# The attention output product in three passes, with its weight parts made in the attention loop

**Profiler page.** How to read it: one execution, slowest core, us unless ns; L and a number is a source line. 1 busy time by engine, 2 the same in 40 slices (tenths; PEclk the granted TensorE clock), 3 DMA queues, 4 the chain that set the end, 5 groups by cost and what they waited for, 6 DMA issues and landing times.

```text
span 1546.9 us, 19770 instructions
## 1 busy us (share of the span) xinstructions
PE 1511.1 (98%) x6985; PEld 1198.9 (78%) x6985; DVE 1154.9 (75%) x1018; ACT 960.8 (62%) x976; POOL 57.3 (4%) x83
## 2 busy tenths in 40 slices
PE   7999999999998899999999999999999999999998
PEld 6866578888776557888888888888888888888886
DVE  1077445555666737889889888888888888888997
ACT  4323244444534526778778778778778778777774
POOL 2000100000111001000000000000000000000100
PEclk9999999999999999999999999999999999999999
DMA  9832155538565218999999999999999999999994
GB/s 364 285 110 95 39 193 184 197 136 201 195 226 207 93 56 290 381 376 364 394 383 353 395 381 359 396 392 352 394 391 355 393 389 353 394 388 355 398 392 179
DMA packets 213025, 455.55 MB, mean 294 GB/s; under 512 B 9857, under 2 KB 36522, under 8 KB 212970
## 3 DMA queue, kind: packets, MB, share of 16 engines
q1 hardware_dynamic: 206624, 441.48, 78.6%
q0 software_dynamic: 3536, 12.96, 2.1%
q10 hardware_dynamic: 2810, 0.40, 0.1%
HBM read 434.89 MB, written 19.92 MB: 294 GB/s over the span
## 4 chain that ended last, share of the span: by engine, by line
PE 94%; DVE 3%; POOL 1%; issue 1%; ACT 0%; DMA 0%; DVEq 0%; POOLq 0%; ACTq 0%
PE bank L2228 59%; PE bank L1833 8%; PE bank L1850 4%; PE bank L1727 4%; PE bank L1760 4%; PE bank L1919 2%; PE bank L2095 2%; PE bank L1749 2%; PE bank L1783 2%; PE bank L2248 2%; PE bank L1989 1%; PE bank L1953 1%; PE bank L2064 1%; DVE small L1427 1%; PE bank L2037 1%; POOL small L572 1%
## 5 line engine op out<-in xcount | busy, mean ns | idle before, releaser
L1586 DVE TENSOR_TENSOR w_lo<-ring,w_hi 128x2048 fp32r<-128x2048 f32 x333 | 756.2, 2290 | 104.7 <-ACT w_hi L978 104.0
L978 ACT ACTIVATE w_hi<-ring 128x2048 fp32r<-128x2048 f32 x333 | 638.0, 1921 | 168.7 <-PE bank L2228 168.4
L2228 PE MATMUL bank<-w_hi,x_hi 128*128 128x512 f32 x896 | 244.3, 394 | 0.6 <-DVE x_lo L1594 0.6
L2228 PE MATMUL bank<-w_hi,x_lo 128*128 128x512 f32 x896 | 240.0, 390 | 0.0
L2228 PE MATMUL bank<-w_lo,x_hi 128*128 128x512 f32 x896 | 239.7, 389 | 0.0
L2228 PEld LDWEIGHTS bank<-w_hi,x_lo 128*128 128x128 f32 x896 | 168.2, 188 | 35.9
L2228 PEld LDWEIGHTS bank<-w_lo,x_hi 128*128 128x128 f32 x896 | 168.2, 188 | 35.1
L2228 PEld LDWEIGHTS bank<-w_hi,x_hi 128*128 128x128 f32 x896 | 164.6, 188 | 32.2 <-issue 0.8
L1151 DVE TENSOR_TENSOR ring_lo<-ring,f_whi 128x1024 fp32r<-128x1024 f32 x66 | 80.6, 1225 | 87.0 <-ACT f_whi L768 87.0
L2228 PE MATMUL bank<-w_hi,t_hi 128*128 128x512 f32 x448 | 122.6, 395 | 0.0
L2228 PE MATMUL bank<-w_hi,t_lo 128*128 128x512 f32 x448 | 121.1, 392 | 0.0
(11 more groups left out here) (296 smaller groups left out, 1552.0 us busy)
## 6 DMA issues: line engine op xcount, KB each, us to landing
ring<-in_moe_w_gu SPq DMA_DIRECT2D x224, 1024.0 KB, 8.0
ring<-in_moe_w_down SPq DMA_DIRECT2D x112, 1024.0 KB, 8.0
ring<-in_ffn_w_gu SPq DMA_DIRECT2D x22, 1024.0 KB, 6.5
ring<-in_hgrn_w_in SPq DMA_DIRECT2D x16, 1024.0 KB, 15.2
ring<-in_ffn_w_down SPq DMA_DIRECT2D x10, 1024.0 KB, 6.9
x_rows<-arena SPq DMA_DIRECT2D x2, 4096.0 KB, 20.1
ring<-in_kv_w SPq DMA_DIRECT2D x6, 1024.0 KB, 6.2
ring<-in_hgrn_w_out SPq DMA_DIRECT2D x4, 1024.0 KB, 11.2
```

The source lines that it names most:

```text
L978: act.activation(w_hi[s % PARTS][:, :], raw[:, s % RAWS, :], ACT.Copy).then_inc(hi_ready, 1)
L1586: dve.tensor_tensor(w_lo[s % PARTS][:, :], raw[:, s % RAWS, :], w_hi[s % PARTS][:, :].bitcast(F32), ALU.subtract).then_inc(lo_ready, 1)
L2228: last = mm(out_, x_[k], w[:, k, 512 * b:512 * b + 512], start=start and k == 0 and n == 0, stop=stop and k == HALF // width - 1 and n == 2)
```

**Timings so far.**

- median of 3 runs: 1549.96 us
- the profiled execution's own time: 1548.52 us
- its span: 1546.9 us
- busy in the span: TensorE, VectorE, ScalarE: 1511.1, 1154.9, 960.8 us
- granted TensorE clock, mean: 0.994 of full
- TensorE busy in 500-510, 510-520, 520-530, 530-540 us: 9.83, 8.18, 9.43, 8.13 us
- VectorE busy in the same stretches: 7.46, 9.27, 8.37, 6.94 us
- ScalarE busy in the same stretches: 5.38, 5.74, 5.11, 5.21 us
- last turn of the attention loop ends: 543.79 us
- first matmul of the experts begins: 588.54 us

**Reference program.**

```python
def nsa_mixer(xn, w_in, w_out, q_norm, kc, vc, ks, vs, kw, vw):
    ...
        return gb[..., 0:1] * o_c + gb[..., 1:2] * o_s + gb[..., 2:3] * o_w

    o = lax.map(block, (q_blocks, g_blocks, jnp.arange(n_qb)))
    o = jnp.moveaxis(o, 0, 1).reshape(B, S, B_HEADS * dh)
    return o @ w_out

    ...
            h = h + nsa_mixer(xn, nsa_w_in[j], nsa_w_out[j], nsa_q_norm[j], kc, vc, ks, vs, kw, vw)
        xn = rms_norm(h, norm_ffn[layer])
        if layer % 2 == 0:
            h = h + swiglu(xn, ffn_w_gu[layer // 2], ffn_w_down[layer // 2])
        else:
            h = h + moe_swiglu(xn, moe_router[layer // 2], moe_w_gu[layer // 2], moe_w_down[layer // 2])
```

**Change tried.** The output product is now made of three passes: `heads_copied` writes the rounded heads to `f_xlo` (the place of `xT`), a new `heads_low` on VectorE writes the rest into `xs`, and `out_half` runs high x high, high x low weight and low x high weight. The two weights of the product are split in eight quarters of 128 x 1024, one in each of the units 2 to 9: a copy by ScalarE and a subtraction by VectorE. The high parts of the first six lie where the experts' first high parts go, so those are now made later (`part_early`), and the low parts after them.

```diff
--- before.py
+++ after.py
@@ -63,6 +63,7 @@
 QUART, F_PARTS = ITEM // 4, 3
 N_QUART = 4 * N_GU + FF // P
 N_PLACE = ((6, 0), (6, 2), (0, 0), (0, 2), (1, 0), (1, 2), (6, 0))
+N_OUT_AT = 4 * (N_KV + N_Q)
 N_PLACE_FREE = (2, 2, 4, 4, 6, 6, 4)
 
 KV_BANK = (4, 5, 6, 7, 0, 1)
@@ -315,8 +316,8 @@
         cs_ps, cs_shift, cs_exp, cs_taken, cp_ready, cpT_ps, cpT_ready = (
             sem(n) for n in ("cs_ps", "cs_shift", "cs_exp", "cs_taken", "cp_ready", "cpT_ps", "cpT_ready"))
         cs_out, csT_ps, heads_ps = sem("cs_out"), sem("csT_ps"), sem("heads_ps")
-        s_ps, max_ready, p_ready, n_ready, pT_ps, pT_dve, pT_act, av_ps, heads_ok = (
-            sem(n) for n in ("s_ps", "max_ready", "p_ready", "n_ready", "pT_ps", "pT_dve", "pT_act", "av_ps", "heads_ok"))
+        s_ps, max_ready, p_ready, n_ready, pT_ps, pT_dve, pT_act, av_ps, heads_ok, heads_lo = (
+            sem(n) for n in ("s_ps", "max_ready", "p_ready", "n_ready", "pT_ps", "pT_dve", "pT_act", "av_ps", "heads_ok", "heads_lo"))
         lg_ps, lg_shift, lg_exp, sel_ready, rank_ps, route_ready = (
             sem(n) for n in ("lg_ps", "lg_shift", "lg_exp", "sel_ready", "rank_ps", "route_ready"))
         raw_full = [sem(f"raw_full{n}") for n in range(RAWS)]
@@ -399,6 +400,9 @@
 
         def n_high(s):
 
+            if s >= N_OUT_AT:
+                d, a = divmod(s - N_OUT_AT, 2)
+                return w_hi[d][:, QUART * a:QUART * a + QUART] if d < 3 else n_arena[2 + a][:, :]
             if s < 6:
                 return (n_arena[0:2] + f_whi[0:2] + n_arena[2:4])[s][:, :]
             i, a = N_PLACE[s // 2 - 3]
@@ -407,6 +411,8 @@
 
         def n_free(s):
 
+            if s >= N_OUT_AT:
+                return (q_ps, 4) if s < N_OUT_AT + 6 else (csT_ps, 2)
             if s < 2:
                 return hT_ps, N_GU
             if s < 4:
@@ -414,6 +420,10 @@
             if s < 6:
                 return res_ps, 8
             return kv_ps, N_PLACE_FREE[s // 2 - 3]
+
+        def heads_rest(tb):
+
+            return f_xhi.rearrange("p k t -> p (k t)")[:, D * tb:D * tb + D].rearrange("p (k t) -> p k t", k=KD)
 
         def left(i):
 
@@ -923,7 +933,7 @@
             def heads_copied(tb, g):
 
                 act.wait_ge(heads_ps, NG * tb + g + 1)
-                act.activation(xT[:, 2 * g:2 * g + 2, P * tb:P * tb + P],
+                act.activation(f_xlo[:, 2 * g:2 * g + 2, P * tb:P * tb + P],
                                heads_bank(g).rearrange("p (k t) -> p k t", k=2), ACT.Copy).then_inc(heads_ok, 1)
 
             q_square(0)
@@ -947,11 +957,15 @@
                     heads_copied(0, u - 1)
                 if u in (7, 9, 11):
                     heads_copied(1, (u - 7) // 2)
-            for s in range(PARTS):
-                act.wait_ge(q_ps, 4)
+                if 2 <= u < 10:
+                    weight_high(N_OUT_AT + u - 2)
+            heads_copied(1, NG - 1)
+
+            def part_early(s, count):
+
+                act.wait_ge(res_ps, count)
                 act.wait_ge(raw_full[s], 16)
                 act.activation(w_hi[s][:, :], raw[:, s, :], ACT.Copy).then_inc(hi_ready, 1)
-            heads_copied(1, NG - 1)
 
             def turned_gained(tb, b, k0, count):
 
@@ -965,7 +979,10 @@
             squared(3, 0, 10)
             turned_gained(0, 3, 4, 2)
             turned_gained(1, 0, 0, 3)
+            part_early(0, 11)
             squared(3, 1, 12)
+            part_early(1, 11)
+            part_early(2, 12)
             act.wait_ge(lg_shift, 1)
             act.activation(m_wt[:, 1, :], m_wt[:, 1, :], ACT.Exp).then_inc(lg_exp, 1)
 
@@ -1445,6 +1462,13 @@
                 dve.tensor_tensor(p3, p3, small[:, st + 16:st + 16 + n].unsqueeze(2).broadcast_to([P, n, w]),
                                   ALU.mult).then_inc(n_ready, 1)
 
+            def heads_low(tb, g):
+
+                dve.wait_ge(heads_ok, NG * tb + g + 1)
+                dve.tensor_tensor(heads_rest(tb)[:, 2 * g:2 * g + 2, :], heads_bank(g).rearrange("p (k t) -> p k t", k=2),
+                                  f_xlo[:, 2 * g:2 * g + 2, P * tb:P * tb + P].bitcast(F32),
+                                  ALU.subtract).then_inc(heads_lo, 1)
+
             def turned_copied(u):
 
                 dve.wait_ge(pT_ps, u + 1)
@@ -1502,6 +1526,12 @@
             query_normed(3)
             turned_copied(1)
             for u in range(2, UNITS):
+                if u <= NG:
+                    heads_low(0, u - 2)
+                if u == NG + 1:
+                    heads_low(0, NG - 1)
+                if u in (8, 10):
+                    heads_low(1, (u - 8) // 2)
                 normalized(u)
                 if u == 2:
                     query_turned(3)
@@ -1518,6 +1548,10 @@
                     compressed_shifted(1)
                 if u == 5:
                     compressed_probs(1)
+                if u < 10:
+                    weight_low(N_OUT_AT + u - 2)
+            heads_low(1, NG - 2)
+            heads_low(1, NG - 1)
             dve.memset(sel_b[:, TB * NE:], 0.0)
             added(0)
             added(1)
@@ -1525,7 +1559,6 @@
             added(2)
             turned_gained(0, 2, 0, 4, 1)
             rest_early(0, 11)
-            rest_early(1, 11)
             added(3)
             turned_gained(1, 1, 4, 2, 4)
             turned_gained(1, 2, 6, 2, 5)
@@ -1562,7 +1595,7 @@
             step(dve.tensor_tensor(m_two, m_one, m_lg.unsqueeze(1).broadcast_to(two), ALU.mult))
             step(dve.tensor_reduce(m_wt, m_two, AX.X, ALU.add))
             dve.tensor_tensor(m_wt[:, 1, :], m_wt[:, 1, :], m_wt[:, 0, :], ALU.subtract).then_inc(lg_shift, 1)
-            rest_early(2, 12)
+            rest_early(1, 11)
 
             dve.tensor_reduce(small[:, S_L + 4:S_L + 5], bank[:, 5, 16:24], AX.X, ALU.max).then_inc(route_ready, 2)
             dve.wait_ge(route_ready, 2)
@@ -1656,6 +1689,8 @@
                 if q:
                     split_to(PARTS, E0)
                 gathered(0, E0)
+                if not q:
+                    rest_early(2, 12)
                 gathered(1, E0, 6)
                 splits[0] = PARTS
                 with dve.Fori(0, NE - 1) as e:
@@ -2055,7 +2090,7 @@
                 tb, g, br = unit(u)
                 copied(u)
                 if br != 1 and NG * tb + g >= 2:
-                    pe.wait_ge(heads_ok, NG * tb + g - 1)
+                    pe.wait_ge(heads_lo, NG * tb + g - 1)
                 for x in range(2):
                     for par in range(2):
                         dst = heads_bank(g)[DH * par:DH * par + DH, :]
@@ -2087,14 +2122,23 @@
                     if k == KD - 1:
                         last.then_inc(lg_ps, 1)
 
-            def out_half(j, ks=range(KD)):
+            def out_half(j, halves=(0, 1)):
 
                 tb, c = divmod(j, 2)
-                arrived(I_OUT + c)
-                for k in ks:
-                    last = mm(bank[:, OUT_BANK[j], :], xT[:, k, P * tb:P * tb + P], cols(I_OUT + c)[:, k, :],
-                              start=k == 0, stop=k == KD - 1)
-                    if k == KD - 1:
+                for a in halves:
+                    s = N_OUT_AT + 4 * c + 2 * a
+                    pe.wait_ge(q_hi, N_QUART + s + 2)
+                    wh, wl = halves_of_item(s)
+                    for kind in range(3):
+                        if kind == 1:
+                            pe.wait_ge(q_lo, N_QUART + s + 2)
+                        if kind == 2:
+                            pe.wait_ge(heads_lo, NG * (tb + 1))
+                        for k in range(4 * a, 4 * a + 4):
+                            x_ = heads_rest(tb)[:, k, :] if kind == 2 else f_xlo[:, k, P * tb:P * tb + P]
+                            last = mm(bank[:, OUT_BANK[j], :], x_, (wl if kind == 1 else wh)[k % 4],
+                                      start=k == 0 and kind == 0, stop=k == KD - 1 and kind == 2)
+                    if a:
                         last.then_inc(res_ps, 1)
 
             pe.wait_ge(kT_ready, 3)
@@ -2174,10 +2218,10 @@
             pe.wait_ge(h_ready, 10)
             turn_rows(0, 2, 0, 4)
             turn_rows(0, 3, 4, 4)
-            out_half(3, range(0, 4))
+            out_half(3, (0,))
             pe.wait_ge(h_ready, 11)
             turn_rows(1, 0, 0, 4)
-            out_half(3, range(4, 8))
+            out_half(3, (1,))
             pe.wait_ge(wr_in, 64)
             pe.wait_ge(n3_dve, 1)
             pe.wait_ge(n3_act, 1)
```

**Forecast.** VectorE and TensorE in turn were taken to lead the attention loop, TensorE alone the output product. 1550.0 - 3.5 (tail) + 9.5 (loop) = 1556.0, taken as 1555.3 us toward the other side's 1548.5; range 1549.3 to 1559.0.

**Effect.** The kernel now needs 0.69% more time.

The changed kernel takes 1558.88 us (median of 4 runs, 1558.15 to 1560.48) against 1549.67 us for the kernel before (4 runs), 9.2 us more: ratio 1.0069, 95% interval 1.0057 to 1.0081 (the two medians alone give 1.0059, inside the interval). The profiled span is 1557.2 us against 1546.9, the mean granted TensorE clock 0.990 against 0.994.

The account below looks back on a forecast made before the run.

Parts of the forecast that it names:

- The product: Output product: 96 new matmuls at 0.228 us each take 21.9 us against 27.7 us, 5.8 us less.
- Behind the loop, product and all: Tail after the attention loop: shorter product, later expert parts and earlier routing together gain 3.5 us.
- The last residual addition: Tail: it ends about 28.1 us after the attention loop's last turn, against 31.1 in the kernel before.
- the last of the three low parts: Tail: the third low part, between the two gathered halves, gives back about 0.6 us of the gain.
- The loop: Attention loop: VectorE's waits and later normalization add 1 to 1.5 us in eight units, about 9.5 us, an estimate.
- Both halves of the mechanism: Attention loop: VectorE idles 0.5 to 0.9 us before most subtractions for ScalarE's copy; normalization releasing the next turn comes later.
- The step that failed: Attention loop: unit-by-unit sum of 1 to 1.5 us in eight units, partly inside waits for TensorE, about 9.5 us.
- The other side: Attention loop: subtractions fall into VectorE's waits for the scores, loop grows by 2 us only, kernel takes 1548.5 us.

Follow-up runs that it names:

- the loop's part alone: Changed kernel's loop copies and subtractions kept, output product one full-precision pass, experts' first parts made as in the kernel before: 1563.79 us, ratio 1.0106 to the kernel before.

**Why the prediction was right in direction and short in size.**

The forecast was 5.3 us more (1555.3 us after 1549.96), and 9.2 us more were measured. It was a sum of 3.5 us gained behind the attention loop, 9.5 us lost in it, and 0.7 us off for the case that the loop hardly grew.

**The cause.** The change makes the kernel 9.2 us slower because eight subtractions of 1.23 us on VectorE were put into the attention loop, where VectorE and TensorE lead in turn. The loop works through 12 units; in each, TensorE turns the shares once VectorE has normalized them. Against the kernel before, run beside each: without these subtractions (the middle pass reading the high parts again) the kernel took 3.1 us less (1545.1 us); with each of them one unit later 4.0 us more (1552.3); with each in the unit in which ScalarE makes its copy 9.2 us more, 8.4 when measured again (1558.9 and 1557.6). So some 7 us come with their work and 4 to 5 us with VectorE standing for ScalarE's copy. Both include what the longer waits did to TensorE's clock.

**The product: 5.8 us less.** Right. 96 matmuls took 0.23 us each, and the pieces 5.48, 11.21 and twice 2.8 us, 22.2 us in place of 27.7: 5.5 us less.

**Behind the loop, product and all: 3.5 us gained.** Near. The last residual addition was forecast at 28.1 us behind the last turn and came at 28.2, held by the late copy and subtraction of the experts' first part. From the product's start to the first expert matmul there were 40.5 us (41.6 in a second profile) where 44.9 stood, and the last of the three low parts, made between the two halves of the gathered rows, then held TensorE for 0.2 us, not 0.6. By the medians the gain is larger, 6 to 7 us: with the same loop but the old product and the old place of the experts' first parts the kernel took 15.5 us more than the kernel before, against 9.2 and 8.4. Compared at the same mean clock, an estimate, it is 4.7 us.

**The loop: 9.5 us lost.** Both halves of the mechanism were seen: the waits in front of the subtractions were forecast at 0.5 to 0.9 us each and were 0.69 to 1.10 in six units, 5.5 us together, and taking them away gave 5.2 us (4.4 against the second measurement). The size was too small: the loop to the product's start grew by 13.0 us in the profile of the changed kernel, and by 14.3 us in that of the kernel with the loop's part alone.

**The step that failed** is this term of the sum, 9.5 us for a loop that cost 13 to 14. It followed the loop unit by unit and counted a longer wait of TensorE only as a wait; it has no term for TensorE's clock, and it gives no reason for leaving it out. The clock did change. The mean granted clock was 0.987 to 0.992 in all eight executions of the changed kernel, and 0.993 to 0.996 in 22 of 23 executions of the kernel before. In the changed kernel's profile the turn of unit 5 began after 2.23 us of waiting and took 1.97 us where 1.09 was usual; the same befell the stretches behind waits of 1.76 and 2.71 us in units 8 and 10.

Two estimates size it. The first is from the profiles. Taking for each step of the loop the shortest found among the profiles of the changed kernel and of two kernels that filled TensorE's waits with matmuls whose results nobody reads gives 65.0 us from normalization 1 to the product at full clock; the kernel before, less the 2.9 us by which its units 2 and 3 exceed those of the kernel without subtractions, gives 55.0. The difference is 10.0 us, near the forecast 9.5. The changed kernel's profile had 70.9 and the kernel before's 57.9, so half clock cost 5.9 us in one and 2.9 in the other: 3.0 us more. Then 10.0 + 3.0 - 4.4, with 1.7 us of other differences between two single profiles, is the 10.3 us between the spans. The second is from the times of 60 executions, which within each kernel rise by 1.0 us for each 0.001 of mean clock that is missing: at the same mean clock the changed kernel is 5.4 us above the kernel before (8.4 by the medians), and the kernel with the loop's part alone 10.1 us (15.5 by the medians). So both put the loop near 10 us without the clock, and the clock's share of the change at some 3 us.

This share is estimated and not shown by an experiment. The two kernels with filled waits raised the clock in the late units of the profiled execution, but they were no faster against the kernel before beside them (9.0 and 9.8 us above it): the filling held some units up, and the second left one of the waits in question open.

**The other side**, subtractions falling into VectorE's waits for the scores with the loop growing by 2 us only, at 1548.5 us: refuted. It drew the forecast 0.7 us below the sum for nothing. With each subtraction one unit later, its copy long made, the loop was still 8.6 us longer than before in the profile, and without the subtractions the kernel took another 7.1 us less. Some of the 9.8 us of work did fall into VectorE's idle times, more of it at the same mean clock, where those 7.1 us are an estimated 3.1.

One thing in the pages of the Trainium skill bears on the price. Its page "VectorE: DVE Perf Modes", section "The TRN2 errata — SBUF-src ops pay a fixed extra latency per instruction", gives (N + 151) / 0.96 ns for an fp32 tensor_tensor addition. For the 1024 elements of these subtractions that makes 1.224 us, an estimate, and the traces agree within 1% with means of 1.215 to 1.226 us.

**What to carry to other kernels.**

Before side work goes into a pipelined loop, ask two things of each engine's program there: is that engine one of those that lead, and is every operand of the new instruction ready one stage before it comes up? A copy and the subtraction that reads it, put at the ends of two engines' programs for the same unit, make the second engine wait for all that the first does in that unit; one unit of distance takes that away at no cost in work, but the work itself still costs time on a leading engine: here 7.1 us for 9.8 us of it by the medians, of which part is TensorE's clock. Work that a shorter product needs but that VectorE cannot take for nothing in such a loop may cost more than the product gives: here the subtractions cost some 12 us, and all the rest of the change gained 3. And a forecast that makes TensorE wait longer in a loop should ask what the clock will do, with rows of a similar wait beside it.

**What the runs showed of the hardware.**

TensorE's clock fell to its lower level (1.2 GHz, half of 2.4) right behind longer waits, but not behind each: the turn at 516.97 us, after a wait of 2.23 us, took 1.97 us, while in the same trace a stretch at 483.87 us, after 2.46 us, ran at full clock, and in the changed kernel's second profile the turn of unit 5 ran at full clock (1.09 us) after the same 2.23 us. With the loop's part alone, a turn took 1.09 us after 3.11 us of waiting, and the products behind it, after 0.78 us more, were at half clock (1.98 us). The fall moves about: 0.83 at 480 to 500 us in the kernel before, 0.66 at 480 to 490 in the second profile of the changed one, 1.00 there in the first. The scatter of the times goes with it: of seven executions of the kernel before, the slowest, with a mean clock of 0.991, took 1552.65 us and the fastest, at 0.995, 1547.08 us, and over all kernels a mean clock lower by 0.001 went with 1.0 us more. Where the lower clock falls moves about, but the mean clock went with the change: 0.987 to 0.992 in eight executions of the changed kernel, 0.993 to 0.995 in ten without the subtractions. Two kernels that differ by a few microseconds need several runs of each with their mean clocks, and a single half-clock stretch in one profile can't be taken as part of the change.
